# Stick-breaking layer: the first three groups in turns of three steps, like-tiled scores and values side by side

### What is the reference?

```python
def _sb_core(q, k, v, qpos, kpos):
    z = jnp.einsum('bqhd,bkhd->bhqk', q, k).astype(jnp.float32) * (SB_HD ** -0.5)
    valid = kpos[None, :] < qpos[:, None]
    log_beta = jax.nn.log_sigmoid(z)
    log_rem = jnp.where(valid, jax.nn.log_sigmoid(-z), 0.0)
    later = lax.cumsum(log_rem, axis=3, reverse=True) - log_rem
    a = jnp.where(valid, jnp.exp(log_beta + later), 0.0).astype(v.dtype)
    return jnp.einsum('bhqk,bkhd->bqhd', a, v)

def _odd_layer(x, pos, caches, prm):
    w_in, w_out, ln_g, ln_b = prm
    q, k, v, g = _split_cols(x @ w_in, (SB_W, SB_W, SB_W, SB_W))
    ...                                   # heads; caches put before k and v
    o = (o.reshape(b, s, SB_W) * jax.nn.silu(g)) @ w_out
    y = _layernorm(ALPHA * x + o, ln_g, ln_b)
    return y, (k, v)
```

### What does the change do?

The first three groups get an order of their own (`stick_triples`). Three steps, two of the prompt and one of the samples, are one turn. The products of the two prompt scores stand side by side (a new job, `rows`), then both their masks; the values of two prompt steps, the samples' score and the samples' value of the turn before stand side by side too. A turn's projections are cut into five parts by number of bundles and laid between. The last group keeps its pipeline, which now also takes over the last turn's steps. The turned weights of the samples get a buffer of their own (`wT1s`), so prompt steps alone alternate between the two others.

```diff
+def stick_triples(steps, fills, after):
+
+    jobs, before = [], []
+    for k in range(0, len(steps), 3):
+        one, two, sample = steps[k:k + 3]
+        part = [flat_jobs(fills[k // 3][len(fills[k // 3]) * j // 5:len(fills[k // 3]) * (j + 1) // 5]) for j in range(5)]
+        jobs += [("rows", one), ("rows", two), ("score", one), ("score", two)] + part[0]
+        jobs += [("turn", before[2])] if before else []
+        jobs += [("cacheT",) + sample + (h,) for h in range(2)] + [("stick", one)] + part[1] + [("weigh", one), ("stick", two)]
+        jobs += [("value", s) for s in before[:2]] + [("score", sample)] + [("value", s) for s in before[2:]]
+        jobs += part[2] + [("weigh", two), ("stick", sample)] + [job for s in before for _, job in after(s)]
+        jobs += [("turn", one), ("turn2", one)] + part[3] + [("turn", two), ("turn2", two), ("weigh", sample)] + part[4]
+        before = [one, two, sample]
+    return jobs
...
-def stick_pipeline(steps, fills, after, tails):
+def stick_pipeline(before, steps, fills, after, tails):
...
         jobs.append(("score", now))
+        if i == 1:
+            jobs.append(("value", before[2]))
+            later.setdefault(2, []).extend(job for _, job in after(before[2]))
         for bundle in fill[:1]:
             jobs += bundle
+        if i == 0:
+            jobs.append(("turn", before[2]))
...
+        if i == 0:
+            jobs += [("value", s) for s in before[:2]]
...
-        fills += share(project(g + 1), [ROOM[s] for s in ("3", "0", "S", "2", "1", "S", "3", "0", "S", "2", "1", "S")])
+        fills += [flat_bundles(turns) for turns in by_threes(share(project(g + 1), [ROOM[s] for s in "30S21S30S21S"]))]
...
+    jobs += stick_triples(steps, fills, after)
+    before = steps[-3:]
...
+        wT1s = flat(probs)[:, 640:1024]
...
-            return wT1[:, nth[s] % 2, i, :] if s in stick_no else wT0[nth[s] % 2][i]
+            if s[0] == "BS":
+                return wT1s
+            return wT1[:, pair_no[s] % 2, i, :] if s in stick_no else wT0[nth[s] % 2][i]
...
+                elif kind == "rows":
+                    wait_bank(pe, ("score", job[1]))
+                    stick_scores(job[1])
```

More of the change, by code:

```diff
@@ L183, in beside, with flat_bundles, by_threes @@
     return [b + conversions[len(conversions) * i // n:len(conversions) * (i + 1) // n] for i, b in enumerate(bundles)]
+def flat_bundles(turns):
+    return [bundle for turn in turns for bundle in turn]
+def by_threes(turns):
+    return [turns[i:i + 3] for i in range(0, len(turns), 3)]
 def flat_jobs(bundles):
@@ L315, in make_schedule, with after @@
         steps += mingle([("B", g, t, blk) for t, blk in order], [("BS", g, p) for p in range(STREAMS // 2)])
-        fills += share(project(g + 1), [ROOM[s] for s in ("3", "0", "S", "2", "1", "S", "3", "0", "S", "2", "1", "S")])
+        fills += [flat_bundles(turns) for turns in by_threes(share(project(g + 1), [ROOM[s] for s in "30S21S30S21S"]))]
+    def after(s):
+        if s[0] == "BS":
+            return [(1, ("bsT", s[1], s[2]))]
+        return [(1, ("otile", s[2]))] if s[1] == GROUPS - 1 and s[3] == 1 else []
+    jobs += stick_triples(steps, fills, after)
+    before = steps[-3:]
     g = GROUPS - 1
     order = [(3, 0), 0, (2, 0), 1, (3, 1), 2, (2, 1), 3, (1, 0), (1, 1), (0, 0), (0, 1)]
-    steps += [("BS", g, s) if s in range(STREAMS // 2) else ("B", g) + s for s in order]
+    steps = [("BS", g, s) if s in range(STREAMS // 2) else ("B", g) + s for s in order]
     operand, second, right, upper = (convert(name) for name in ("out100", "out110", "out101", "out111"))
     six = {t: [("out", 1, 0, t, 0)] for t in tiles}
-    fills += [[[("g", g, 0, 0)] + operand[:2]], [[("g", g, 0, 1)] + operand[2:3], [("sig", g, 0), ("sigm", g, 0)]],
+    fills = [[[("g", g, 0, 0)] + operand[:2]], [[("g", g, 0, 1)] + operand[2:3], [("sig", g, 0), ("sigm", g, 0)]],
               [[("g", g, 1, 0)] + operand[3:], [("silu", g, 0), ("ocvt", 0)]], [[("g", g, 1, 1)], [("silum", g, 0), ("ocvt", 1)] + second[:2]],
@@ L328, in make_schedule @@
               [six[3], [("ocvt", S_TILE)]], [six[2]], [], [six[S_TILE]], [[("out", 1, 1, 3, 0)]], []]
[L329 to L332, removed]
+    jobs += stick_pipeline(before, steps, fills, after, {len(steps) - 2: right[:2]})
     light, before, first, last = steps[-4:]
@@ L673, in trunk_kernel @@
         stick_no = {s: i + 1 for i, s in enumerate(sb_steps)}
+        pair_no = {s: i for i, s in enumerate(s for s in sb_steps if s[0] == "B")}
         last_lower = [j for j in schedule if j[0] == "out" and j[1] == 0 and j[4] == 1 and ("begin", 0, j[3]) not in where][-1]
@@ L996, in transposes, with stick_scores @@
                 i.then_inc(filled[where[job][0]], 1)
+            def stick_scores(s):
+                _, g, t, blk = s
+                for j in range(t + 1):
+                    wait_drained(pe, ("kT", g, j))
+                for part in range(2):
+                    wait_drained(pe, ("q", g, blk, part))
+                for h in range(2):
+                    r = slice(HD * h, HD * h + HD)
+                    mm(ps(("score", s))[:, h, 0:width(s)], qT1[r, g % 2, blk, tok(t)], kT[r, g % 2, blk, 0:width(s)], True, False)
             pe.wait_ge(consts_in, 16)
@@ L1078, in _ @@
                     n = width(s)
-                    wait_bank(pe, job)
                     o = ps(job)
+                    if ("rows", s) not in schedule:
+                        wait_bank(pe, job)
                     if s[0] == "M":
@@ L1130, in _ @@
                     elif s[0] == "B":
[L1131 to L1138, removed]
+                        if ("rows", s) not in schedule:
+                            stick_scores(s)
                         for h in range(2):
@@ L1226, in _ @@
                                 m = mm(o[HD * h:HD * h + HD, 0:P], v_n[:, g % 2, j, c0:c0 + HD],
-                                       wT1[:, nth[s] % 2, h, tok(j)], j == 0, j == last)
+                                       turned(s, h)[:, tok(j)], j == 0, j == last)
                     else:
@@ L1481, in _ @@
                     s = job[1]
-                    w = wT1[:, nth[s] % 2, 0, :]
+                    w = turned(s, 0)
                     wait_filled(act, job)
@@ L1491, in _ @@
                     wait_filled(act, job)
-                    nc.scalar.copy(wT1[:, nth[s] % 2, 1, 0:width(s)], ps(job)[:, 0:width(s)]).then_inc(done, 1)
+                    nc.scalar.copy(turned(s, 1)[:, 0:width(s)], ps(job)[:, 0:width(s)]).then_inc(done, 1)
                 elif kind == "value" and job[1][0] == "D":
```

### What does the profiler show before the change?

The page is one execution under the profiler, slowest core; times in us unless marked ns, Lnnn a source line. Parts: engine busy times, 40 slices in busy tenths (PEclk is TensorE's granted clock), DMA queues, the critical chain, the costliest instruction groups (busy, mean ns, idle before and its releaser), DMA issues.

```text
span 842.9 us, 17104 instructions
## 1 busy us (share of the span) xinstructions
PE 813.1 (96%) x6676; PEld 707.9 (84%) x6676; DVE 524.9 (62%) x1045; ACT 412.1 (49%) x945; POOL 74.8 (9%) x102
## 2 busy tenths in 40 slices
PE   6999999999999999999999999999999999999995
PEld 6996688888888899778899998888988888887674
DVE  4265355665665657766942565666577676778877
ACT  4233533334444456532324555675566665687710
POOL 2120000100000000000310010001100110121002
PEclk9999999999999999999999999999999999999998
DMA  7631211211323334514133334333332333334103
GB/s 234 153 97 50 75 44 52 64 49 42 121 77 105 112 97 134 158 61 137 57 124 109 114 101 140 92 106 110 128 101 91 127 126 115 117 125 132 60 30 125
DMA packets 67533, 86.25 MB, mean 102 GB/s; under 512 B 6016, under 2 KB 53920, under 8 KB 67456
## 3 DMA queue, kind: packets, MB, share of 16 engines
q1 hardware_dynamic: 63712, 74.47, 28.7%
q0 software_dynamic: 3744, 10.70, 4.0%
HBM read 74.25 MB, written 10.90 MB: 101 GB/s over the span
## 4 chain that ended last, share of the span: by engine, by line
PE 80%; issue 9%; DVE 5%; ACT 4%; POOL 2%; DMA 1%; SPq 0%; DVEq 0%; POOLq 0%; ACTq 0%
PE turn L955 24%; PE pair L955 17%; PE value L955 16%; PE proj L955 15%; PE turn L995 3%; PE turn L1171 2%; POOL rstd L928 1%; PE value L995 1%; PE proj L995 1%; PE proj L1171 1%; DVE w_lo L1604 1%; ACT w_hi L1371 1%; DMA x_sb<-in_x_prompt_dram 1%; PE pair L995 1%; DVE probs L1719 0%
## 5 line engine op out<-in xcount | busy, mean ns | idle before, releaser
L1604 DVE TENSOR_TENSOR w_lo<-stage,w_hi 128x512 fp32r<-128x512 f32 (+1 forms) x136 | 91.9, 682 | 114.4 <-ACT w_hi L1371 114.0
L955 PE MATMUL turn<-w_hi,xT_hi 128*128 128x256 f32 (+2 forms) x340 | 106.0, 312 | 1.0 <-DVE xT_lo L1609 0.7
L955 PE MATMUL turn<-w_hi,xT_lo 128*128 128x256 f32 (+2 forms) x340 | 102.5, 301 | 0.0
L955 PE MATMUL turn<-w_lo,xT_hi 128*128 128x256 f32 (+2 forms) x340 | 102.4, 301 | 0.0
L1371 ACT CAST w_hi<-stage 128x512 fp32r<-128x512 f32 (+1 forms) x144 | 87.4, 616 | 19.2 <-PE value L955 6.5
L955 PEld LDWEIGHTS turn<-w_hi,xT_hi 128*128 128x128 f32 x340 | 64.8, 191 | 3.7 <-DVE x_sb L1851 1.5
L955 PEld LDWEIGHTS turn<-w_hi,xT_lo 128*128 128x128 f32 x340 | 64.8, 191 | 2.5
L955 PEld LDWEIGHTS turn<-w_lo,xT_hi 128*128 128x128 f32 x340 | 64.9, 191 | 2.1
L1451 ACT ACTIVATE work<-pair,peak 128x512 f32<-128x512 f32 (+4 forms) x80 | 40.9, 516 | 46.2 <-DVE peak L1708 46.1
L1719 DVE TENSOR_TENSOR_SCAN probs<-probs 128x512 f32<-128x512 f32 (+4 forms) x80 | 61.4, 801 | 1.6
L955 PE MATMUL value<-w_hi,xT_hi 128*128 128x256 f32 (+2 forms) x194 | 60.1, 310 | 0.7 <-DVE w_lo L1604 0.7
(11 more groups left out here) (535 smaller groups left out, 2079.6 us busy)
## 6 DMA issues: line engine op xcount, KB each, us to landing
stage<-in_w_in_odd_dram SPq DMA_DIRECT2D x64, 256.0 KB, 2.7
stage<-in_w_in_even_dram SPq DMA_DIRECT2D x44, 256.0 KB, 2.8
k_c<-in_cache_sb_k_dram SPq DMA_DIRECT2D x32, 256.0 KB, 3.5
v_c<-in_cache_sb_v_dram SPq DMA_DIRECT2D x32, 256.0 KB, 2.9
mlaK<-in_cache_diff_k_dram SPq DMA_DIRECT2D x8, 512.0 KB, 4.1
mlaK<-in_cache_diff_v_dram SPq DMA_DIRECT2D x8, 512.0 KB, 4.5
stage<-in_w_out_even_dram SPq DMA_DIRECT2D x16, 256.0 KB, 2.6
stage<-in_w_out_odd_dram SPq DMA_DIRECT2D x16, 256.0 KB, 2.6
```

Source lines behind the costliest of these rows:

```text
L955: return nc.tensor.matmul(o, l, r, start=first, stop=last)
L1604: v.tensor_tensor(piece(w_lo[:, sec % 2, words]), piece(stage[:, n % STAGES, :]), piece(w_hi[:, sec % 2, words].bitcast(F32)), ALU.subtrac ...
```

### How long did it take before?

| what | before |
|---|---|
| median of 3 runs | 844.55 us (844.47 to 845.53) |
| profiled execution | 844.67 us, span 842.9 us, granted clock 0.996 |
| busy over the span | PE 96%, weight loads 84%, DVE 62%, ACT 49%, POOL 9% |
| window 540 to 590 us | PE 49.47, DVE 32.92, ACT 30.62 us of 50, granted clock 1.00 |
| window 590 to 640 us | PE 49.10, DVE 32.50, ACT 29.97 us of 50, granted clock 1.00 |
| window 640 to 690 us | PE 49.70, DVE 35.89, ACT 32.87 us of 50, granted clock 1.00 |
| TensorE waits for the copy at L1744, 500 to 740 us | 2.5 us in 7 waits, none over 0.4 us |

### What did the forecast say?

The prediction took the changed stretch to be bound by TensorE. From 844.55 us it took 6 for fewer tile shape changes and 2 for weight-copy waits, and added 1 for new waits: 837.5 us, range 832.5 to 843.5.

### Faster or slower?

Run time went up by 2.4%.

The changed kernel takes 865.29 us (863.82 to 866.51) against 844.51 us before: 20.8 us or 2.4% slower, ratio 1.0242, 95% interval 1.0221 to 1.0264. 837.5 us had been forecast.

A forecast was written before the change was run, and what follows sets the result against it.

The forecast's parts named there:

- That TensorE bounds the stretch: Roughly 500 to 740 us: TensorE busy 49 of 50 us, so time comes off only if it needs less.
- That fewer changes of tile shape save 6 us: Per three steps, four shape changes less at 0.16 us, over twelve turns: 7.7 us, of which 6 are taken.
- That waits for the copy of turned weights go, 2 us: TensorE's waits for copies of turned weights mostly go, as values come much later than their turns: 2 us saved.
- That new waits cost 1 us: Prompt steps' stick and weigh get about three fifths of a turn, uneven projection parts shorten gaps: 1 us lost.
- The strongest way to the other side: ScalarE waits for VectorE's scan, projections' copies come late, TensorE waits about 1 us per turn: 850 us; slower: 0.10.

### Why was the prediction wrong?

**The measured outcome and its main cause.** The kernel got 20.8 us slower (865.3 against 844.5 us). In each of the twelve turns of three steps, TensorE stands still ahead of the samples' score, because the PSUM bank pair that it needs still holds the first step's score, which VectorE reads once more at the end of its chain: 15.8 us in twelve waits, 17.3 us with one in the last group, where there was 0.3 us before. Behind four of these waits the granted clock fell, for 6.8 us more. With only the two prompt steps of a turn swapped, so that the narrow one's short chain holds that bank, all twelve waits went (1.0 us was left, in the last group) and the kernel took 851.3 us; with the samples' score moved behind the next part of the projections it took 853.9 us, the wait down to 1.7 us. What then still lay above the kernel before was other waits: with the steps swapped, 27.4 us in all against 18.1.

**That TensorE bounds the stretch** (busy for 49 of 50 us, clock 1.00). True of the kernel before, and not of the new order, which in windows of 50 us keeps it busy for 43.8 to 47.8 us. Putting 24 changes of tile shape back, in the kernel with the later samples' score, by setting the two prompt scores apart again, made TensorE busy 4.4 us longer and the kernel no slower (852.7 us after 853.9). "Bound by TensorE" is a property of an order of jobs; the sum took it over to another order unexamined.

**That fewer changes of tile shape save 6 us.** Right in kind, a little high. Taken as the span less TensorE's waits and the clock missing, TensorE's own time fell by an estimated 4.8 us (824.8 to 820.0 us; 3.5 to 5.4 us by the other kernels of the same grouping). The forecast counted 48 changes less, and the traces have 45. At 0.11 us each they cost less than the 0.16 us read off as a group's fixed time. The two other pairs of kernels lie on both sides: 0.18 us for a change with the two prompt scores set apart again, 0.09 us with a bundle of projections put between value and score in the kernel before. The Trainium skill, "TensorEngine Tiling (Array Packing)", section "Key Properties", says that changing the tiling mode drains TensorE. The 4.4 us of busy time for 24 changes agree with a cost for each change; the drain itself isn't seen in these traces.

**That waits for the copy of turned weights go, 2 us.** Right: 2.5 us before, 0.3 us after.

**That new waits cost 1 us.** This is the step that failed. TensorE's waits grew by 19.6 us net in all (18.1 to 37.7 us). The argument was that VectorE and ScalarE are busy for two thirds of the time or less (VectorE was busy for 35.89 of 50 us, 72%, from 640 to 690 us of the kernel before) and that a prompt step's stick and weigh have three fifths of a turn before its transposes come. The deadline that mattered is another and earlier: the bank. Two pairs of score banks and three scores in a turn mean that the third needs the first's, two fifths into the turn, and the chain to be through by then is 8.1 us at 512 columns (three activations of 1.06 us, then 1.23, 2.34 and 1.23 us on VectorE). It could have been summed beforehand from the durations of one step's instructions, which were the same in the kernel before (1.03, 1.06 and 1.06 us from 651 us on, and 1.21, 2.34 and 1.22 us from 657 us on). A busy share says nothing of it. The Trainium skill, "Trainium Kernel Development and Optimization", section "Best Practices", warns that "TensorE tiling speeds up compute but not PSUM evacuation". These runs agree: in the second layer every wait of 1.8 us and more, in all of them, was for a bank or for a copy out of one.

**The strongest way to the other side** had been seen as ScalarE standing at the exponential of the first step until VectorE has scanned it, with the projections' copies late behind it and TensorE waiting 1 us in each turn, 850 us in all. (Twelve waits of 1 us, half of the 6 us and the 2 us of waits gone add up to 851.6 us.) ScalarE did stand there, for 2.4 us in the turn at 625 us, but for copies of projections TensorE waited only 2.4 us in the whole stretch (0.9, 0.9 and 0.6 us). The large wait was for the bank that the same scan holds. Cured of it, the kernel still took 850.1 to 853.9 us, with waits for banks of values and for samples' results that stand behind activations or scans in an engine's list. The clock, which adds to such waits, had no term at all.

**What stays open.** The best variant, narrow step first and the samples' transpose later, took 850.1 us (846.8 to 850.5), 0.5% more than before (ratio 1.0052, 1.0031 to 1.0073), with 26.7 us of waits against 18.1 and 1.7 us of clock. In the changed stretch one of its waits is 2.5 us and the others are 1.2 us or less; no run removed them all, so it isn't shown whether this grouping can be faster than the kernel before.

### What carries over to other kernels?

Before jobs are regrouped, write down for each bank when it is wanted again and what chain must end by then, in durations, and count that chain from where its first job stands in each engine's own list, since engines go through it in order. Where TensorE is busy for 98% of a stretch, its order already fits its chains: here 5 us of its work saved cost 26 us in waits and clock. Where a pipeline has two buffers, let the step with the short chain be the one whose buffer is wanted soonest.

### What did the runs show of the hardware?

A single wait of about 2 us on a TensorE that was otherwise busy could be followed by a fall to the lower clock. In the changed kernel waits of 2.46, 2.19, 2.19 and 2.59 us (at 485, 531, 625 and 714 us) were followed by windows of 5 us at 0.66 to 0.69, with 1.7 us of clock missing each, so that a wait of 2.2 us cost 3.9 us. With the narrow step first and the samples' transpose later, too, a wait of 2.5 us at 680 us went with 1.7 us of missing clock.

The length of a single wait doesn't decide it, though. In the same changed kernel another wait of 2.59 us, at 673 us, left the clock at 1.00. With the samples' score later, waits of 2.1 us at 530 and 621 us left it at 1.00. With a bundle between value and score in the kernel before, a wait of 1.9 us at 599 us went with a window at 0.66, and waits of 2.4 us at 576 and 677 us with windows at 1.00. Several shorter waits in a row were enough in one place: with only the narrow step first, waits of 0.6, 1.0 and 1.5 us between 678 and 684 us were followed by 1.7 us of missing clock. Single waits of about 1 us in the changed kernel (at 652 us, for one) left it at 1.00.
